# A new order for the part ahead of the experts, with wide one-hots and 8 KB route rows

**Profiler page.** The page is one execution under the profiler, slowest core; times in us unless marked ns, Lnnn a source line. Parts: engine busy times, 40 slices in busy tenths (PEclk is TensorE's granted clock), DMA queues, the critical chain, the costliest instruction groups (busy, mean ns, idle before and its releaser), DMA issues.

```text
span 2159.8 us, 29220 instructions
## 1 busy us (share of the span) xinstructions
PE 1788.6 (83%) x8699; PEld 1571.2 (73%) x8699; DVE 1565.5 (72%) x2702; ACT 635.5 (29%) x865; POOL 1079.8 (50%) x556
## 2 busy tenths in 40 slices
PE   1795770599788799998888878878969999999995
PEld 0684650487567688998888878878958888888884
DVE  4879499400564494999988977979718888888887
ACT  1232120132512223333233323314313333333332
POOL 1447569654123234776666556546423444444442
PEclk9798895799899799999899989989979999999998
DMA  7561210131212124786667688696598999999995
GB/s 300 195 240 42 78 58 0 58 97 59 78 69 78 43 81 155 223 280 211 219 222 221 194 279 283 204 337 219 180 329 304 352 357 351 350 357 359 347 354 179
DMA packets 323325, 450.26 MB, mean 208 GB/s; under 512 B 16694, under 2 KB 246326, under 8 KB 320216
## 3 DMA queue, kind: packets, MB, share of 16 engines
q1 hardware_dynamic: 234928, 285.79, 38.3%
q0 software_dynamic: 36864, 134.23, 18.9%
q10 hardware_dynamic: 51498, 29.82, 4.5%
HBM read 397.35 MB, written 52.43 MB: 208 GB/s over the span
## 4 chain that ended last, share of the span: by engine, by line
PE 45%; DVE 23%; issue 17%; POOL 9%; DMA 2%; ACT 2%; ACTq 1%; DVEq 1%; POOLq 0%
PE ps L822 14%; PE ps L823 14%; PE ps L824 14%; POOL w_lo L451 8%; DVE hot L1346 5%; DVE gathered L1303 3%; DVE hot L1342 2%; DVE dots L1307 1%; PE ps L967 1%; PE ps L915 1%; ACTq L785 1%; POOL gathered L487 1%; PE ps L937 1%; DMA ada_w<-in_w_ada 1%; POOL tile_lo L480 1%
## 5 line engine op out<-in xcount | busy, mean ns | idle before, releaser
L451 POOL TENSOR_TENSOR w_lo<-w_raw,w_hi 128x2048 fp32r<-128x2048 f32 x44 | 350.3, 7965 | 426.3 <-ACT w_hi L605 426.3
L730 ACT ACTIVATE tile_hi<-tile_raw 128x1024 fp32r<-128x1024 f32 x256 | 271.4, 1061 | 783.8 <-PE ps L824 701.0
L822 PE MATMUL ps<-hT_hi,tile_hi 128*128 128x384 f32 x1024 | 362.3, 354 | 62.6 <-POOL tile_lo L480 61.8
L480 POOL TENSOR_TENSOR tile_lo<-tile_raw,tile_hi 128x1024 fp32r<-128x1024 f32 x128 | 308.7, 2413 | 208.6 <-ACT tile_hi L730 208.1
L487 POOL DMA_INDIRECT gathered<-in_peer_v,expert_v x128 | 223.1, 1743 | 292.2 <-DVE ps L1422 260.6
L823 PE MATMUL ps<-hT_lo,tile_hi 128*128 128x384 f32 x1024 | 354.0, 346 | 0.0
L824 PE MATMUL ps<-hT_hi,tile_lo 128*128 128x384 f32 x1024 | 353.3, 345 | 0.0
L822 PE MATMUL ps<-tile_hi,wt_hi 128*128 128x512 f32 x768 | 299.6, 390 | 11.9 <-DVE wt_lo L1403 11.9
L822 PE MATMUL ps<-w_hi,hT_hi 128*128 128x512 f32 x448 | 179.9, 402 | 147.1 <-POOL w_lo L451 132.8
L823 PE MATMUL ps<-tile_lo,wt_hi 128*128 128x512 f32 x768 | 299.3, 390 | 0.0
L824 PE MATMUL ps<-tile_hi,wt_lo 128*128 128x512 f32 x768 | 299.2, 390 | 0.0
(11 more groups left out here) (193 smaller groups left out, 2907.4 us busy)
## 6 DMA issues: line engine op xcount, KB each, us to landing
tile_raw<-in_peer_uT SPq DMA_DIRECT2D x128, 512.0 KB, 4.8
tile_raw<-in_peer_v SPq DMA_DIRECT2D x128, 512.0 KB, 6.6
w_raw<-in_w_in SPq DMA_DIRECT2D x28, 1024.0 KB, 5.2
ada_w<-in_w_ada SPq DMA_DIRECT2D x24, 1024.0 KB, 4.9
acts_dram<-acts SPq DMA_DIRECT2D x128, 192.0 KB, 3.7
routes_dram<-stage ACTq DMA_DIRECT2D x24, 1024.0 KB, 13.1
acts_in<-acts_dram SPq DMA_DIRECT2D x128, 192.0 KB, 5.4
routes_in<-routes_dram SPq DMA_DIRECT2D x128, 192.0 KB, 6.3
```

What stands on the lines that cost most here:

```text
L451: pool.tensor_tensor(w_lo[:, half], w_raw[:, half], w_hi[:, half].bitcast(F32), ALU.subtract).then_inc(w_low, 1)
L480: pool.tensor_tensor(by_k(tile_lo[:, raw % 2]), tile_raw[raw], by_k(tile_hi[:, raw % 2].bitcast(F32)), ALU.subtract).then_inc(tile_low, 1)
L730: act.activation(by_k(tile_hi[:, raw % 2]), tile_raw[raw], ACT.Copy).then_inc(tile_high, 1)
L822: pe.matmul(dst, sh, mh, start=start, stop=False)
```

**Timings so far.**

| | before |
|---|---|
| time, median of 3 runs | 2162.14 us |
| the profiled execution: its time, its span | 2161.6 us, 2159.8 us |
| busy PE, DVE, ACT, POOL | 1788.6, 1565.5, 635.5, 1079.8 us |
| PE waited for POOL's w_lo, 0 to 840 us | 140.8 us in 3 waits, the longest 96.2 us |
| first expert tile's high part, on the chain | at 842.65 us |
| mean granted clock of TensorE | 0.918 of full speed |

**Task.**

```python
ada = silu(c) @ w_ada + b_ada                     # 1024 x 6144
sh1, sc1, g1, sh2, sc2, g2 = split(ada, 6)
h = rms_norm(x, norm_mix_gain) * (1 + sc1) + sh1
q, k, v, g_ret, c_val, c_gate, gate_r, gate_c = split(h @ w_in)      # 1024 x 7168
ret = silu(g_ret) * head_group_norm(retention(rotary(q), rotary(k), v))   # 4 heads
u = causal_depthwise_conv(c_val * sigmoid(c_gate), w_dw) + b_dw      # 31 taps, 1024 channels
conv = silu(layer_norm(u)) @ w_pw2
x = x + g1 * ((sigmoid(gate_r) * ret + sigmoid(gate_c) * conv) @ w_out)
h = rms_norm(x, norm_ffn_gain) * (1 + sc2) + sh2
# PEER: 8 heads; top 16 of 128 keys on either half, top 16 of the 256 sums: 128 of 16384 experts per token
qv = h @ w_q;  s1, s2 = qv_halves @ subkeys1.T, @ subkeys2.T
wts = softmax(top_s);  act = gelu(peer_u[eidx] . h)
x = x + g2 * sum(wts * act * peer_v[eidx])
out = rms_norm(x, final_norm_gain)
```

**Modification.** It does six things. (1) The convolution runs channel pair by channel pair, accumulates in two PSUM banks, and writes SBUF with its last tap; the gate and value columns alternate so that it can begin on the first half of the channels. (2) Three weight units are in flight instead of two, with w_lo written over w_raw, and the chunks are unrolled. (3) x, scaled by its root mean square alone, is transposed early; shift and scale are made as columns and applied to the transposed x. The later adaLN sums run in quarters with the sum in PSUM. (4) Head products, per-head normalisation and the merge stand between the half chunks; x1, h2 and their squares go block by block. (5) One-hot groups are three wide operations in place of one wide and eight narrow ones, with their columns read from PSUM; the routes products use one pair of banks instead of two; top-k reads the scores in place and its loop is unrolled. (6) The routes lie in DRAM as 3 x 128 x 128 x 128, so a write has 8 KB rows where it had 512 B, and a tile's read has three rows of 512 B per partition where it had one of 1.5 KB.

```diff
+            def conv_pass(p):
+                for tap in range(TAPS):
+                    for t in (2 * p, 2 * p + 1):
...
+                        bank = ps[:, 6 + t % 2]
...
+                            ins = dve.scalar_tensor_tensor(out=conv[:, t] if tap == TAPS - 1 else bank,
+                                                           in0=glu[:, t, tap:tap + T], scalar=colsT[:, t, tap:tap + 1],
+                                                           in1=bank, op0=ALU.mult, op1=ALU.add)
...
-        w_raw = at("w_raw", [P, 2, HU, NC], W)
-        w_hi = at("w_hi", [P, 2, HU, NC], W + 16 * KB, F32R)
-        w_lo = at("w_lo", [P, 2, HU, NC], W + 32 * KB, F32R)
+        w_raw = at("w_raw", [P, SLOTS, HU, NC], W)
+        w_lo = at("w_lo", [P, SLOTS, HU, NC], W, F32R)
+        w_hi = at("w_hi", [P, SLOTS, HU, NC], W + 24 * KB, F32R)
...
+        chunks = [(kind, n) for n in range(2) for kind in ("c_gate", "c_val")] + [("q", 0), ("k", 0)]
+        chunks += [(kind, n) for kind in ("v", "g", "gate_r", "gate_c", "pw", "out") for n in range(D // NC)]
+        chunks += [("query", n) for n in range(w_peer_q.shape[2] // NC)]
...
+            for u in range(SLOTS, UNITS):
+                while done < min(ADA_QUARTERS, 6 * (u - SLOTS + 1)):
+                    ada_quarter(done)
+                    done += 1
+                weight_unit(u)
...
+            for k in range(KD):
+                dve.tensor_scalar(xT[:, k], xT[:, k], sc_col[:, k:k + 1], sh_col[:, k:k + 1],
+                                  ALU.mult, ALU.add).then_inc(h_full, 1)
...
+                dve.scalar_tensor_tensor(out=total if j == KD - 1 else last_banks, in0=ada_q[:, a % (2 * ADA_BUFS)],
+                                         scalar=cond[:, j:j + 1], in1=total if j == 0 else last_banks,
...
+            glu_product(0)
+            conv_pass(0)
+            glu_product(1)
+            conv_pass(1)
...
+            head_products(0)
+            head_products(1)
+            unit(U)
+            head_values(0)
+            head_values(1)
+            head_products(2)
+            head_products(3)
+            unit(U + 1)
+            head_values(2)
+            head_values(3)
+            unit(U + 2)
+            unit(U + 3)
...
-                wide = [P, GT, NKEYS]
-                dve.tensor_tensor(hot[:, slot, :, 0], iota.unsqueeze(1).broadcast_to(wide),
-                                  hot_cols[:, K2, slot * GT:(slot + 1) * GT].unsqueeze(2).broadcast_to(wide), ALU.is_equal)
-                for t in range(GT):
-                    col = slice(slot * GT + t, slot * GT + t + 1)
-                    ins = dve.tensor_scalar(hot[:, slot, t, 1], iota, hot_cols[:, K1, col], hot_cols[:, WT, col],
-                                            ALU.is_equal, ALU.mult)
-                ins.then_inc(hot_ready, 1)
+                for key in (K1, K2):
+                    st.inc(dve.tensor_tensor(hot[:, slot, :, key], iota_wide,
+                                             hot_cols[:, key, group].unsqueeze(2).broadcast_to(wide), ALU.is_equal))
+                st.wait_apart()
+                dve.tensor_tensor(hot[:, slot, :, K1], hot[:, slot, :, K1],
+                                  hot_cols[:, WT, group].unsqueeze(2).broadcast_to(wide), ALU.mult).then_inc(hot_ready, 1)
...
-        routes_dram = nc.dram_tensor("routes_dram", [TILES, P, TD], F32, kind="Internal").ap()
+        routes_dram = nc.dram_tensor("routes_dram", [ND, P, NKEYS, P], F32, kind="Internal").ap()
+        hot_cols = ps[:, 2, 0:3 * 2 * GT].rearrange("p (c t) -> p c t", c=3)
...
-                sp.dma_start(routes_in[:, j], routes_dram[m]).then_inc(weighted_in[j], 16)
+                sp.dma_start(routes_in[:, j].rearrange("p (b t) -> p b t", b=ND),
+                             routes_dram[:, :, bass.ds(m, 1)].rearrange("b p o t -> p b (o t)")).then_inc(weighted_in[j], 16)
...
-                            act.dma_start(routes_dram[keys, :, bass.ds(b * P, P)].rearrange("a p t -> p a t"),
-                                          stage[:, keys]).then_inc(stage_written, 16)
+                            act.dma_start(routes_dram[bass.ds(b, 1), :, keys].rearrange("o p a t -> p (o a) t"), stage[:, keys]).then_inc(stage_written, 16)
```

More of the change, by code:

```diff
@@ L349, in _, with weight_unit @@
         def _(sp):
[L350 to L355, removed]
+            def weight_unit(u):
+                kind, n = chunks[u // 2]
+                view, col = weights[kind]
+                if u >= SLOTS:
+                    unit_is_done(sp, u - SLOTS)
+                half = u % 2
+                sp.dma_start(w_raw[:, u % SLOTS], view[:, HU * half:HU * half + HU, col + n * NC:col + (n + 1) * NC]
+                             ).then_inc(w_loaded[u % SLOTS], 16)
@@ L361, in _ @@
             sp.dma_start(cond, c.rearrange("a (p j) -> p (a j)", j=KD)).then_inc(c_in, 16)
[L362 to L380, removed]
+            for a in range(KD - 1):
+                ada_first(a)
@@ L381, in _ @@
+            weight_unit(0)
+            ada_first(KD - 1)
+            for u in range(1, SLOTS):
+                weight_unit(u)
+            done = 0
+            for u in range(SLOTS, UNITS):
+                while done < min(ADA_QUARTERS, 6 * (u - SLOTS + 1)):
+                    ada_quarter(done)
+                    done += 1
+                weight_unit(u)
+                if u == 2 * CH["pw", 1] + 3:
                     job_is_ready(sp, "ret", RET_HEADS - 1, 1)
                     sp.dma_start(x1, x[0].rearrange("(b p) d -> p b d", p=P)).then_inc(x_again, 16)
-            with sp.Fori(0, N_WQ) as ch:
-                for half in range(2):
-                    weight_unit(w_q_v, ch * NC, ch * 2 + (2 * (WQ - 1) + half), half)
@@ L452, in low_part @@
                                    ALU.subtract).then_inc(w_low, 1)
[L454 to L472, removed]
@@ L474, in _, with gate_product, gain_product @@
-            with pool.Fori(WQ, N_CH - 1) as ch:
-                for half in range(2):
-                    low_part(ch * 2 + half, half)
+            def gate_product(n):
+                ch = CH["gate_r", n]
+                for b in range(NB):
+                    bank_is_read(pool, ch, b)
+                    g = ret_gate[:, b, n * NC:(n + 1) * NC]
+                    pool.tensor_tensor(g, g, gate_tmp[:, b], ALU.mult).then_inc(gate_used, 1)
+            def gain_product(blocks):
+                pool.wait_ge(row_in, 16)
+                pool.wait_ge(gate_used, 2 * NB)
+                for b in blocks:
+                    pool.tensor_tensor(ret_gate[:, b], ret_gate[:, b], row, ALU.mult).then_inc(gain_applied, 1)
@@ L478, in tile_low_part @@
+            for u in range(UNITS):
+                low_part(u)
+                for n in range(2):
+                    if u == 2 * CH["gate_r", n] + 4:
+                        gate_product(n)
+                if u == 2 * CH["gate_r", 1] + 5:
+                    gain_product(range(NB // 2))
+                if u == 2 * CH["gate_r", 1] + 6:
+                    gain_product(range(NB // 2, NB))
             def tile_low_part(n, raw):
@@ L598, in weight_high @@
-            def weight_high(ch, half, first=False):
-                act.wait_ge(w_loaded[half], 16 * ch)
-                if half == 0 and not first:
-                    act.wait_ge(half_done, ch - 1)
-                if half == 1 and not first:
-                    act.wait_ge(bank_ready, 4 * ch)
-                act.activation(w_hi[:, half], w_raw[:, half], ACT.Copy).then_inc(w_high, 1)
-            transposed_high("hT", hT_hi)
-            weight_high(1, 0, first=True)
-            weight_high(1, 1, first=True)
@@ new lines, in block_half @@
+            def block_half(dst, n):
+                b, half = divmod(n, 2)
+                return dst[:, HU * half:HU * half + HU, b * P:(b + 1) * P]
+            for n in range(2 * NB):
+                job_is_ready(act, "xT", n)
+                act.activation(block_half(xT, n), job_bank("xT", n).rearrange("p (a b) -> p a b", a=HU),
+                               ACT.Copy).then_inc(job_freed("xT", n), 1)
+            weight_high(0)
+            for k in range(KD):
+                act.wait_ge(h_full, k + 1)
+                act.activation(hT_hi[:, k], xT[:, k], ACT.Copy).then_inc(h_high, 1)
@@ new lines, in _ @@
+            for ch in range(CH["pw", 0]):
+                weight_high(2 * ch + 2)
+                if ch == CH["gate_c", 0]:
+                    square_root(2, cv_s, cv_v)
+                if ch == CH["gate_c", 1]:
+                    act.wait_ge(y_ready, KD)
+                    for t in range(KD):
+                        act.activation(conv[:, t], conv[:, t], ACT.Silu, bias=colsT[:, t, TAPS + 2:TAPS + 3],
+                                       scale=colsT[:, t, TAPS + 1:TAPS + 2]).then_inc(y_silu, 1)
+                    for t in range(KD):
+                        act.wait_ge(y_silu, t + 1)
```

(222 more changed lines are left out.)

523 lines of the change are left out of this document (248 added, 275 removed).

**Effect.** The kernel now needs 11.5% less time.

The kernel after took 1916.2 us (median of four runs, 1912.3 to 1918.88), beside 2165.02 us for the kernel before in the same runs: a ratio of 0.8851, 95% interval 0.8823 to 0.8878. The profiled execution spans 1917.1 us, with a mean granted clock of 0.960 of full speed, where it was 0.918.

A forecast was written before the change was run, and what follows sets the result against it. Ahead of the experts nothing saturates, the largest hole being a GpSimd wait; in the value half TensorE is full. The sum was 2162 - 175 - 30 + 8 = 1965 us, between 1905 and 2035.

The forecast's parts named there:

- the first expert half: First expert half (peer_u): cheaper one-hot groups and fewer small packets in the writes of routes, -30 us.
- the part ahead of it: Everything ahead of the experts: stall removed and work moved, less new waiting and slower loads, net -175 us.
- the two longest stretches of w_lo: Ahead of the experts: of 158.9 us of GpSimd subtractions, about 140 us is stall from SBUF contention with VectorE, removed.
- an earlier first chunk: Ahead of the experts: adaptive modulation on transposed x starts chunk 1 some 15 us earlier.
- a shorter tail behind the convolution's mean: Ahead of the experts: per-head normalisation, squares per block and scores between half chunks hide perhaps 50 us.
- 25 us of waiting for the convolution: Ahead of the experts: convolution must end before the mean; its 248 steps plus adaLN sums cost TensorE about 25 us.
- a few more: Ahead of the experts: faster loads of w_ada ahead of weights cost a few us more.
- a group of one-hots: First expert half: a wide group costs about 3 x 1.4 us instead of 5.0 us, 0.8 us less in 48 groups.
- the new layout of the routes: First expert half: fewer small packets in the writes of routes, counted within the -30 us.
- The second half: Value half: TensorE full, DMA share 0.99, tiles read routes in three times as many 512 B rows, +8 us.

**Why the prediction was right, and which of its terms were off.**

The kernel went from 2165.0 to 1916.2 us, 249 us less. I forecast 1965 us, 197 less, in a range from 1905 to 2035. The direction and the main cause were right; the term that missed most was that for the first expert half. That the sum for the part ahead of it came out so closely is luck, as told below.

**The main cause is that GpSimd was shut out while VectorE ran the convolution between SBUF operands.** The prediction took about 140 us of the two longest stretches of w_lo for stall (158.9 us for four subtractions that take 4.6 us unhindered). With only the convolution changed, its sums in PSUM and its taps by channel pairs, the kernel before dropped from 2167.9 to 2028.9 us, the mean of the convolution began 137.6 us earlier, and TensorE's wait for w_lo fell from 140.8 to 8.0 us. With the sums alone put back in SBUF in the kernel after, and the channel pairs kept, it rose from 1916.2 to 2009.8 us, with subtractions in groups of three over 42 to 53 us. The convolution steps took 748 to 778 ns each in all four kernels, so little of the price was VectorE's; it was paid by the engine beside it and passed on to TensorE. The clock was a small part of it: behind each of the two long waits 10 to 13 matmuls came 0.43 us apart in place of 0.23, at a granted clock of 0.50, which is 1.2 GHz in place of 2.4; I make that some 5 us in all. The two experiments, 139 and 94 us, differ by 45 us: the rest of the change is worth that much more where GpSimd is shut out than where it isn't. I take it that the third unit and the new order absorb part of the wait; no run separates them.

The Trainium skill, on the page "SBUF — State Buffer", section "Who interferes with whom", says that a VectorE instruction with two SBUF inputs contends with a GpSimd instruction that reads SBUF, and one with at most one SBUF input outside the two-port modes does not. The traces agree on both sides: w_lo lasted 104.5 us beside steps with glu and conv in SBUF, and 4.62 us beside steps with glu in SBUF and the sum in PSUM. The section calls this an exclusive lock. The traces show more: a waiting subtraction did not get in between two of the steps either, for 100 us, to the end of a run of 168 steps in 115.7 us.

**The rest ahead of the experts** came out at the total, -175.6 against a forecast of -175 us, with two terms wrong in opposite ways. The prediction had 15 us for an earlier first chunk, 140 for the stall and 50 for a shorter tail behind the convolution's mean, less 25 us of waiting for the convolution and a few more. Counted at 21.8 us a chunk: the first chunk starts 13.2 us earlier (74.6 to 61.4 us, forecast 15); TensorE's excess over its chunks up to the mean falls from 146.3 to 9.7 us (136.6); and from the mean to the experts it takes 325.7 us for ten chunks where it took 329.7 us for nine, so 25.8 us less where I had put 50. The 25 us of TensorE waiting for the end of the convolution aren't there: the last tap ends at 332.0 us and the mean's matmuls start at 332.7 us, with TensorE busy for 270.6 of the 272 us before. The two misses cancel, by luck.

**The first expert half: -30 us forecast, -68.1 measured.** This is the mis-sized term. I priced a group of one-hots at three wide operations of 1.4 us, by the mean of the wide operation before (1401 ns), against 5.0 us for one wide and eight narrow ones. That made 0.8 us in each of 48 groups, 38 us, of which I took 30, with the new layout of the routes folded in. The wide operation measures 1216 to 1221 ns in the kernel after, so a group fell from 5.02 to 3.57 us of VectorE, 70 us in all. By the operation's median before (1224 ns) I could have had that. With the narrow one-hots put back alone the kernel took 43 us more, 41 of them in this half. The layout of the routes in DRAM, with writes in 8 KB rows, was worth 16 us (17 us of this half); by the traces because a write no longer holds ScalarE's queue for 4.4 us. Together 58 of the 68 us, if the two add; the other 10, with the top-k that reads the scores in place among its candidates, were not isolated.

The prediction also took the one-hots for a matter of VectorE's own speed. By the traces they were the same contention as above, seen from the other side. A narrow operation had a mean of 529 ns and a median of 337 ns in the kernel before, because some of them waited for GpSimd's tile_lo (the longest took 3024 ns); with narrow one-hots put back, eight took 2.22 us where they met no tile_lo and 4.17 us where they did. The wide ones, with one operand in PSUM, never waited. So the direction of this term was right by means that held the waits, which the prediction did not name.

**The second half: +8 us forecast, +0.7 measured.** I took three times as many rows of 512 B at a DMA share of 0.99 to cost time. With 1.5 KB rows put back in the kernel after, that half takes 523.7 us, as it does with 512 B rows. The busy share of the DMA engines was thus not the bound; TensorE, busy for 519.8 of 520 us there, was.

**What to carry to other kernels.**

When one engine's instruction of fixed size takes ten times its usual time in one stretch of the timeline, look at the operands of the engine beside it: if VectorE reads two SBUF operands back to back there, move the running sum to PSUM before reordering anything. Compare an operation's mean with its median: where they differ, as 529 and 337 ns do here, price the work by the median and look for what the rest waits for, which may be GpSimd holding VectorE. Savings that attack the same wait don't add: here PSUM sums are worth 139 us without the new order and 94 us on top of it.

**What the runs showed of the hardware that was not expected.**

- GpSimd can be kept out for a whole chain of VectorE instructions, not for one. A w_lo begun at 299.5 us ended at 404.0 us, 4.3 us after the end of this run of steps:

```profile
283.95 115.74 DVE L1112 SCALAR_TENSOR_TENSOR conv<-glu,colsT,conv 128x512 f32<-128x512 f32 x168 [0.34 <-DVE qk L1134]
```

- Where VectorE's sums each waited for the one before (adaLN sums of 2.35 us), GpSimd did get in between: w_lo took 4.6 to 6.6 us, and it was now the sum begun behind it that lasted longer, 5.4 to 6.6 us. Which gap between instructions GpSimd needs was not tried.
- GpSimd can hold up VectorE instructions that read only one tensor from SBUF. In the kernel with narrow one-hots put back, these take their columns from PSUM and write SBUF; one took up to 2562 ns, beside a tile_lo of 2.4 us, where the median is 347 ns.
- The busy share of the DMA engines over 520 us of the second half read 0.99 with 1.5 KB rows and 1.01 with 512 B rows in one of its reads, and the time of that half was the same within 0.1 us.
- Issuing a 1 MB write held ScalarE's queue for 4.4 us (median) with 512 B rows and for 0.35 us with 8 KB rows, while the landing time hardly changed (12.7 and 11.8 us).
